# A hybrid mixer re-ordered: sparse attention beside gate projections and delta-rule decay work

### What does this kernel compute?

```python
def hybrid_mixer(u, pos, w_in, w_out, conv_w, a_log, dt_bias, norm_g):
    a_q, a_k, a_v, i_q, i_k, i_w, b_qkv, b_a, b_b, b_z = jnp.split(u @ w_in, EVEN_SPLITS, axis=-1)
    out_a = dsa_attention(...)   # indexer score, top-k keys, softmax with a distance penalty
    out_b = gdn_mixer(b_qkv, b_a, b_b, b_z, conv_w, a_log, dt_bias, norm_g)
    return jnp.concatenate([out_a.astype(u.dtype), out_b], axis=-1) @ w_out

def gdn_mixer(qkv, a, b, z, ...):
    qkv = jax.nn.silu(causal_depthwise_conv(qkv, conv_w))
    q, k = l2_normalize(q), l2_normalize(k)      # per head
    ...
    o = rms_norm(o, norm_g) * jax.nn.silu(z)     # z: the gate

def gated_delta_rule(q, k, v, g, beta):
    gc = jnp.cumsum(to_chunks(g), axis=-1)
    decay = jnp.exp(jnp.where(incl, gc[..., :, None] - gc[..., None, :], -jnp.inf))
    m = jnp.where(strict, jnp.einsum('nbhid,nbhjd->nbhij', kb, kc) * decay, 0.0)
    t_inv = lax.linalg.triangular_solve(eye + m, ...)   # inverse of a unit lower-triangular matrix
    u = t_inv @ vb
    w = t_inv @ (kb * jnp.exp(gc)[..., None])
    attn_intra = jnp.where(incl, jnp.einsum('nbhid,nbhjd->nbhij', qc, kc) * decay, 0.0)
    ...

mod = (cs @ mod_w[layer] + mod_b[layer])         # conditioning columns
```

### Which lines change?

The two value slots of the projection move before the delta rule's six, and the two gate slots move out of the projection: the first is made between the first two score products and the heads' loop, the second in two halves beside heads 0 to 2 (`hyb_product`, `first_gate`, `delta_beside`). The norms of q and k, the spread of the decay rows, the decay matrices (`DEC`) and their exponentials move beside the heads too, on all three engines. The logits and weights of the attention lie in another buffer. After the attention, level 0 of the inverse is no longer three products: its result is identity minus the masked matrix (`GU`) and minus its transpose (`GD`), so PE only transposes. Operands that only the scan needs (`GA`, `KBG`, `VB`, `QG`, `KTOK`) are made between the levels (`operands`), and the transposes of values and keys stand ahead of levels 3 and 5. Of the conditioning items, three each move to the layer normalisations behind three feed-forward phases (`ffn0_end`, `ffn1_end`, `ffn2_end`), two of the mixer's move behind the delta rule's output, and the last phase keeps two. The total stays 72.

```diff
...
-SILU_AT = {10: (0,), 11: (1, 2), 12: (3, 4), 13: (5,)}
+SILU_AT = {11: (0,), 12: (1,), 13: (2, 3, 4, 5)}
...
-HYB_COLS = [0, 256, 512, 768, 1536, 1792, 2120, 2376, 2632, 2888, 3144, 3400, 1024, 1280, 3664, 3920]
+HYB_COLS = [0, 256, 512, 768, 1536, 1792, 1024, 1280, 2120, 2376, 2632, 2888, 3144, 3400, 3664, 3920]
...
-        MODS = {"ffn0": (0, 12, 12), "hyb": (0, 24, 12), "ffn1": (1, 0, 14), "ffn2": (1, 14, 14), "mla": (1, 28, 8)}
+        MODS = {"ffn0": (0, 12, 12), "ffn0_end": (0, 24, 3), "hyb": (0, 27, 9), "ffn1": (1, 0, 14), "ffn1_end": (1, 14, 3),
+                "ffn2": (1, 17, 14), "ffn2_end": (1, 31, 3), "mla": (1, 34, 2)}
...
-        hyb_slots = ["aq", "aq", "ak", "ak", "iq", "iq"] + ["bq"] * 6 + ["av"] * 2 + ["bz"] * 2
+        hyb_slots = ["aq", "aq", "ak", "ak", "iq", "iq"] + ["av"] * 2 + ["bq"] * 6 + ["bz"] * 2
...
+        L_HYB, BZ_AT = len(loads), hyb_slots.index("bz")
...
+        for n, kind in enumerate(hyb_slots):
+            turn = hyb_turn[n]
+            u = plan(f"hy{n}", 5 if kind == "bz" else n % 4, free=("cin_ready", turn) if kind == "bq" else ("bz_silu", turn) if kind == "bz"
+                     else ("hy_copied", 6 + turn if kind == "av" else n + 1))
+            load(A["hyb_in"][n], SLOT, u.full)
...
-        LOG = ar(8768, 2, 2, T)
-        PRB = ar(9792, 2, 2, T)
+        LOG = X[:, 0:4, :].rearrange("p (a b) t -> p a b t", a=2)
+        PRB = X[:, 4:8, :].rearrange("p (a b) t -> p a b t", a=2)
...
+                if 1 in halves:
+                    full(last, f"hy{n}")
+
+            for n in range(2, hyb_slots.index("bz")):
+                if n == 6:
+                    indexer()
+                hyb_product(n)
...
-            for n, name in enumerate(("l2_q", "l2_k")):
-                head_sums(name, L2SQ[:, 4 * n:4 * n + 4], lambda h: ("qk_squared", 1))
-            pe.wait_ge(S("gd_rows_copied"), 1)
-            b = open_bank("gd_cols")
-            for tt in range(TT):
-                last = nc.tensor.transpose(b[:, 4 * tt:4 * tt + 4], GRW[:, tt * P:(tt + 1) * P], IDN[0:4, 0:4])
-            full(last, "gd_cols")
...
-            def attention(tag, heads, score, value, probs, att, beside=None):
+            def attention(tag, heads, score, value, probs, att, beside=None, between=None):
...
+                if between:
+                    between()
...
-            for nm, row in (("g", GRW), ("b", GRB)):
+            def first_gate():
+
+                hyb_product(BZ_AT)
+                pe.wait_ge(S("gd_rows_copied"), 1)
+                b = open_bank("gd_cols")
+                for tt in range(TT):
+                    last = nc.tensor.transpose(b[:, 4 * tt:4 * tt + 4], GRW[:, tt * P:(tt + 1) * P], IDN[0:4, 0:4])
+                full(last, "gd_cols")
...
+            def row_spread(nm, row):
+
...
+
+            def delta_beside(h):
+
+                if h == 0:
+                    for n, name in enumerate(("l2_q", "l2_k")):
+                        head_sums(name, L2SQ[:, 4 * n:4 * n + 4], lambda h: ("qk_squared", 1))
+                if h in (1, 2):
+                    hyb_product(BZ_AT + 1, (h - 1,))
+                if h == 3:
+                    row_spread("g", GRW)
+                if h == 4:
+                    head_spread(("l2s0", "l2s1"), HSEL, RR[0:4, 0:T], ("recip", ROOT["l2_q"]))
+                if h == 6:
+                    head_spread(("l2s2", "l2s3"), HSEL, RR[0:4, T:2 * T], ("recip", ROOT["l2_k"]))
+
+            attention("dsa", 8,
+                      lambda h, qt: (AQ[64 * (h % 2):64 * (h % 2) + 64, h // 2, qt * P:(qt + 1) * P],
+                                     AK[64 * (h % 2):64 * (h % 2) + 64, h // 2, :]),
+                      lambda pair, kb: AV[:, kb, pair * P:(pair + 1) * P], PRB, ATT_T, delta_beside, first_gate)
+
+            row_spread("b", GRB)
...
+                for n in range(2):
...
-                b = open_bank(f"gd_v{n}")
+                pe.wait_ge(S("inv_masked"), n + 1)
+                b = open_bank(f"gx0_{n}")
                 for m in range(4):
...
+                    last = nc.tensor.transpose(b[:, m * P:(m + 1) * P], GOFF[:, 4 * n + m, :], IDN)
+                full(last, f"gx0_{n}")
+            for l in range(1, 7):
+                if l == 3:
+                    values_turned()
+                if l == 5:
+                    keys_turned()
...
+            def gate_silu(n):
+
+                b = full(f"hy{n}").rearrange("p (a t) -> p a t", a=2)
+                a = 2 * (hyb_turn[n] - 1)
+                freed(go(BZ[:, a:a + 2, :], b, ACT.Silu), f"hy{n}")
...
-                if n == 9:
+                if n == 11:
...
-            wait(act, uses["l2_k"].free)
-            go(RR[0:4, :], RR[0:4, :], ACT.Sqrt).then_inc(S("rinv"), 1)
...
+            def delta_beside(h):
+
+                if h == -1:
+                    gate_silu(BZ_AT)
+                if h == 1:
+                    for n, name in enumerate(("l2_q", "l2_k")):
+                        wait(act, uses[name].free)
+                        go(RR[0:4, n * T:(n + 1) * T], RR[0:4, n * T:(n + 1) * T], ACT.Sqrt).then_inc(S("rinv"), 1)
+                if h == 2:
+                    gate_silu(BZ_AT + 1)
+                if h == 3:
+                    for n in range(2):
+                        b = full(f"gd_g{n}")
+                        go(EGR[:, 4 * n:4 * n + 4, :].rearrange("p a t -> p (a t)"), b, ACT.Exp).then_inc(S("egr"), 1)
+                if h == 5:
+                    act.wait_ge(S("dec_arg"), 1)
+                    go(DEC, DEC, ACT.Exp).then_inc(S("dec_exp"), 1)
+                    act.wait_ge(S("kd_arg"), 1)
+                    go(s_kd, s_kd, ACT.Exp).then_inc(S("kd_exp"), 1)
+
+            attention("dsa", 8, LOG, PRB, ATT_T, delta_beside)
...
@@ -2032,16 +2087,18 @@
 
             pool.wait_ge(S("x_ready"), 2)
             mod_loads("ffn0")
+            mod_loads("ffn0_end")
+            mod_loads("hyb", 0, 2)
             pool.wait_ge(S("u_ready"), 5)
...
-            mod_loads("hyb")
+            mod_loads("hyb", 2)
...
-            mod_loads("ffn1")
-            mod_loads("ffn2")
+            for tag in ("ffn1", "ffn1_end", "ffn2", "ffn2_end"):
+                mod_loads(tag)
...
+                if f"{ffn}_end" in MODS:
+                    mods(f"{ffn}_end", 0, MODS[f"{ffn}_end"][2])
...
-            mods("hyb", 0, MODS["hyb"][2])
+            mods("hyb", 0, MODS["hyb"][2] - 2)
...
+            def delta_beside(h):
 
                 if h == 0:
-                    qk_rows()
-                if h not in (3, 5):
-                    return
-                for n in range(h - 3, h - 1):
-                    b = full(f"l2s{n}")
-                    x = flat(QKV[:, 2 * n:2 * n + 2, :])
-                    freed(stt(x, x, float(np.float32(P ** -0.5)), b, M, M) if n < 2 else tt_(x, x, b, M), f"l2s{n}")
+                    b = full("gd_cols")
+                    freed(V.tensor_copy(s_gc, b[:, 0:8]), "gd_cols")
+                if h == 1:
+                    for n, name in enumerate(("l2_q", "l2_k")):
+                        b = full(name)
+                        freed(ts_(RR[0:4, n * T:(n + 1) * T], b[0:4, 0:T], 1.0, M, NORM_EPS, AD), name)
+                if h in (2, 3):
+                    dve.wait_ge(S("rinv"), ROOT["l2_q"] + h - 2)
+                    row = RR[0:4, (h - 2) * T:(h - 1) * T]
+                    V.reciprocal(row, row).then_inc(S("recip"), 1)
+                if h == 4:
+                    gc_pr = s_gc.rearrange("p (t h) -> p h t", t=2)
+                    wait(dve, uses["gd_cols"].free)
+                    for n in range(2):
+                        b = full(f"gd_g{n}")
+                        dve.wait_ge(S("egr"), n + 1)
+                        for m in range(4):
+                            g, tt = 2 * n + m // 2, m % 2
+                            ins = ts_(DEC[:, 4 * n + m, :], b[:, m * P:(m + 1) * P], s_gc[:, 4 * tt + g:4 * tt + g + 1], SU, 0.0,
+                                      ALU.min)
+                        if n:
+                            tell(ins, "dec_arg", 1)
+                        lastc = b.rearrange("p (h t n) -> p h t n", h=2, t=2)[:, :, :, P - 1]
+                        freed(tt_(s_kd[:, 4 * n:4 * n + 4].rearrange("p (h t) -> p h t", h=2), lastc,
+                                  gc_pr[:, 2 * n:2 * n + 2, :], SU), f"gd_g{n}")
+                if h == 6:
+                    dve.wait_ge(S("dec_exp"), 1)
+                    link(tt_(DEC, DEC, over(KCH[:, 7, :], 8), M))
+                if h in (5, 7):
+                    for n in range(h - 5, h - 3):
+                        b = full(f"l2s{n}")
+                        x = flat(QKV[:, 2 * n:2 * n + 2, :])
+                        freed(stt(x, x, float(np.float32(P ** -0.5)), b, M, M) if n < 2 else tt_(x, x, b, M), f"l2s{n}")
...
-            dve.wait_ge(S("tables_in"), 48)
-            dve.wait_ge(S("dec_exp"), 1)
-            link(tt_(DEC, DEC, over(KCH[:, 7, :], 8), M))
```

(165 more changed lines are left out.)

35 lines of the change are left out of this document (1 added, 34 removed).

### What does the profiler show before the change?

One profiled execution on the slowest core, in us unless ns is written; L12 is line 12 of the kernel. 1 busy time (PEld: TensorE's weight loads), 2 busy tenths in 40 slices (PEclk: granted clock), 3 DMA queues, 4 the chain that ended last, 5 costly groups with the idle time before them and its releaser, 6 DMA issues.

```text
span 2355.2 us, 32265 instructions
## 1 busy us (share of the span) xinstructions
PE 2186.5 (93%) x13320; PEld 1646.6 (70%) x13320; DVE 1331.9 (57%) x2487; ACT 317.6 (13%) x610; POOL 214.0 (9%) x264
## 2 busy tenths in 40 slices
PE   6999898989999998799997978999999997999997
PEld 3577753433333333799976858799989995578996
DVE  4667432321111111678856565688869866757774
ACT  2133100111111111100001332000000001340000
POOL 0000021223223232000000000000000000000000
PEclk9999899999999999899997969999999998999998
DMA  9865359989999986466665400475746563413541
GB/s 372 306 234 225 149 200 414 404 339 385 387 389 373 382 344 240 204 241 224 221 247 186 144 0 1 146 265 211 273 160 252 196 221 137 161 65 133 172 156 50
DMA packets 85969, 542.28 MB, mean 230 GB/s; under 512 B 24540, under 2 KB 24796, under 8 KB 33472
## 3 DMA queue, kind: packets, MB, share of 16 engines
q1 hardware_dynamic: 48448, 413.49, 45.8%
q0 software_dynamic: 36656, 124.83, 14.4%
q10 hardware_dynamic: 720, 1.91, 0.2%
HBM read 634.49 MB, written 27.26 MB: 281 GB/s over the span
## 4 chain that ended last, share of the span: by engine, by line
PE 81%; DVE 9%; DMA 8%; issue 1%; ACT 1%; POOL 0%; SPq 0%; DVEq 0%; POOLq 0%; ACTq 0%
PE ps L1187 30%; PE ps L1108 13%; PE ps L1137 6%; PE ps L976 3%; PE ps L1242 3%; PE ps L839 3%; PE ps L1205 3%; PE ps L1337 2%; DMA ring<-in_exp_up,moe_expert_rows 2%; DMA ring<-in_mod_w 2%; PE ps L1087 2%; PE ps L865 1%; DVE ring L2078 1%; DVE ring L2162 1%; PE ps L1550 1%
## 5 line engine op out<-in xcount | busy, mean ns | idle before, releaser
L1187 PEld LDWEIGHTS ps<-h,ring 128*128 128x128 f32 x4480 | 500.9, 192 | 0.2
L1187 PE MATMUL ps<-h,ring 128*128 128x128 f32 x4480 | 500.9, 275 | 0.0
L2078 DVE TENSOR_TENSOR ring<-ring 128x512 f32<-128x512 f32 (+4 forms) x412 | 350.5, 869 | 41.3 <-DMA ring<-moe_rows 22.6
L1108 PE MATMUL ps<-ring,h 128*64 128x512 f32 x1536 | 347.0, 605 | 13.8 <-DMA ring<-in_exp_up,moe_expert_rows 7.2
L1108 PEld LDWEIGHTS ps<-ring,h 128*64 128x64 f32 x1536 | 112.7, 140 | 232.2 <-issue 232.0
L2162 DVE SCALAR_TENSOR_TENSOR ring<-ring,ada_acc 128x1024 f32<-128x1024 f32 x152 | 179.8, 1223 | 51.1 <-DMA ring<-in_mod_w 39.2
L2472 DVE COPY hidden<-ps 128x256 f32<-128x256 f32 x48 | 20.4, 424 | 306.8 <-PE ps L1118 306.8
L1137 PE MATMUL ps<-ring,hidden 128*64 128x512 f32 x768 | 177.1, 603 | 7.2 <-DMA ring<-in_exp_down 4.9
L1187 PE MATMUL ps<-ring 128*128 128x128 f32 x1464 | 166.7, 275 | 0.0
L1187 PEld LDWEIGHTS ps<-ring 128*128 128x128 f32 x1464 | 165.4, 192 | 0.2
L1957 POOL DMA_DIRECT2D ring<-in_mod_w x72 | 38.7, 539 | 1044.6 <-DVE ring L2162 757.5
(11 more groups left out here) (433 smaller groups left out, 2619.3 us busy)
## 6 DMA issues: line engine op xcount, KB each, us to landing
ring<-in_exp_up SPq DMA_DIRECT2D x64, 2048.0 KB, 11.1
ring<-in_mod_w POOLq DMA_DIRECT2D x72, 1024.0 KB, 6.5
ring<-in_exp_down SPq DMA_DIRECT2D x32, 2048.0 KB, 9.8
ring<-in_ffn_gate SPq DMA_DIRECT2D x44, 1024.0 KB, 4.8
ring<-in_ffn_up SPq DMA_DIRECT2D x44, 1024.0 KB, 5.9
ring<-in_ffn_down SPq DMA_DIRECT2D x32, 1024.0 KB, 5.0
ring<-in_ada_late POOLq DMA_DIRECT2D x16, 1024.0 KB, 5.7
ring<-in_hyb_in SPq DMA_DIRECT2D x16, 1024.0 KB, 4.9
```

The costliest lines, as they stand in the source:

```text
L1108: last = mm(b[64 * e:64 * e + 64, :], xt[:, k // 2, k % 2, 64 * e:64 * e + 64], ws[e][:, k, :], start=k == 0, stop=k == KT - 1)
L1187: ins = mm(dst, a[:, kt, :], b[:, kt, :], start=first and n < 2 and kt == 0, stop=last and n > 4 and kt == half - 1)
L2078: return V.tensor_tensor(out_, a, b, op)
```

### What were the times without the change?

| | before |
|---|---|
| time, median of 3 runs | 2350.71 us (2350.44 to 2353.17) |
| profiled execution: time / span | 2356.96 / 2355.2 us |
| PE busy | 2186.5 us (93%) |
| DVE busy | 1331.9 us (57%) |
| ACT busy | 317.6 us (13%) |
| chain that ended last | PE 81%, DVE 9%, DMA 8%, ACT 1% |
| granted TensorE clock, whole span | 0.955 of full |

### What did the forecast say?

The mixer was taken as bound by chains crossing engines, not one busy engine. Terms 16 - 1 + 16 - 4 = 27 us, plus about 2 us in the last attention phase, gave 2322 us, range 2311 to 2337 us.

### Did it help?

Faster: a run takes 0.67% less time than it did.

The kernel takes 2336.69 us (median of 7 runs, 2332.85 to 2349.0) against 2353.17 us before (7 runs beside them, 2349.78 to 2354.87). The ratio is 0.9933, with a 95% interval of 0.9911 to 0.9954: 15.8 us or 0.67% faster (the two medians lie 16.5 us apart). The forecast was 2322 us, 14.7 us too fast; it had 29 us of gain in it.

The account below looks back on a forecast made before the run.

Parts of the forecast that it names:

- Fewer conditioning items free the indexer: Ahead of the indexer: seven items instead of twelve let DVE finish before PE arrives, ending PE's 14.3 us wait; gain 14 us.
- The gate's leaving the projection: Mixer's serial projection: the gate's 13.81 us leave it, so the heads' loop starts some 16 us earlier.
- The heads' loop gets 1 us longer: Heads' loop of 42 us: takes in gate, norms and decay work, about 6 us of DVE, yet lengthens only 1 us.
- PE's work fits if the clock comes back under the denser load: Heads' loop, granted clock 0.67, PE busy 33.79 of 42 us: condition for lengthening the loop by only 1 us.
- ACT's switches: Heads' loop, slower case: at half clock, added PE work and switches of ACT's function stretch it by 25 us.
- From the last head to level 1: Loop's end to level 1 of the inverse, 26 us: about 10 us of work is left there; gain 16 us.
- The moved operands give 4 us back: Levels of the inverse: operands moved between them and PE's transposes cost 4 us of the gain.
- 2 us in the last attention phase: Last attention phase: fewer conditioning items precede the heads, gaining about 2 us.

### Why was the prediction right about the direction and wrong about the size?

The main cause of the measured gain: work was taken from two places where PE waited for DVE, ahead of the indexer (through ACT's relus) and between the last head and level 1 of the inverse. The first is shown by a run. With only the conditioning items put back in front of the indexer, its wait came back (11.8 us, against 1.1), the heads started 12.8 us later, and the kernel took 2349.48 us for 2336.69 (the kernel before took 2354.09 and 2353.17 us beside them), no longer clearly faster than before. The second is read from the traces alone: 12.2 us for 27.2, after the decay work, the norms and the products of level 0 had left that stretch. The main cause of what was missing: the heads' loop, which took up that work, took 47.0 us for 36.4, because PE had 12.4 us more to do in it and only 5.0 us of idle time to do it in. That gave 10.6 us back.

By its terms the forecast was 16 - 1 + 16 - 4 + 2 = 29 us; the same terms measure 16.2 - 10.6 + 15.0 - 2.8 + 0.2 = 18.0 us in the two profiled executions. Of the 11 us that are missing there, 9.6 are the loop's.

Point by point:

- *Fewer conditioning items free the indexer: 14 us.* Right: the score products' stretch fell by 13.9 us. It was also right that this moves the convolution little, because DVE then waits 19.29 us for ACT's exponential. The gate's leaving the projection was to make the heads start about 16 us earlier: 16.2 were measured behind the last down product, and 12.8 of them were gone when the items went back, so what was moved besides the items brings 3.4 there.
- *The heads' loop gets 1 us longer.* Wrong, and the step that failed: "PE's work fits if the clock comes back under the denser load". The added work of PE was given only as "more" than DVE's 6 us. The trace before had a price for it: 6.9 us for a gate slot (two took 13.81), 3.6 for the head sums and 2.0 for the spread of the decay rows, an estimate of 12.5 us from these rows, and 12.4 were measured (31.4 us busy of 36.4 before, 43.8 of 47.0 with the change). Against that stood 5.0 us of idle time, so all hung on the clock, and it came back in one half only. In the first half PE worked without a gap for 24.38 us, and the clock rose from 0.59 to 0.88. In the second half it fell to 0.62, around a wait for DVE's added decay work, and 58 products took 19.45 us of PE. With PE's sums and spreads cut to 32 columns or fewer products the loop took 36.1 us; with them whole and DVE's and ACT's added work cut to 8 columns it took 39.1 us, at a clock of 0.88 in both halves. So with the clock back the loop was still 2.7 us longer than before; the 6.2 us by which the same 58 products ran faster there are the larger part of the miss. The 6.9 us of the second gate slot were not what made the loop long: taken out of it, they shortened it by 0.4 us, since the rest ran at a lower clock. ACT's switches, which the prediction named as a way to a slower kernel, were not it either: 5.1 us more of them left 47.0 us.
- *From the last head to level 1: 16 us.* Right: 15.0 us.
- *The moved operands give 4 us back.* Nearly right: levels 1 to 6 took 2.8 us longer.
- *2 us in the last attention phase.* Wrong, but small: its heads began 1.4 us earlier behind the normalisation (95.4 us for 96.7, counted from its input projection), but all that follows the mixer takes 848.1 us for 848.3.

What stays open is why the clock stayed down. With the loop's code unchanged the loop took 47.0 us in two profiles and 42.2 in the one with the items put back, so part of its length is the clock that happens to be granted, and each of the cut-down kernels was profiled once. The idle time of the second half doesn't explain it: 3.21 us with a clock of 0.62, and 3.51 us with 0.89 where PE's sums and spreads were cut. In that run, and in the one with DVE's and ACT's work cut, the clock fell after the wait for DVE as well but was back within 5 us, and with the items put back it fell ahead of that wait. What makes it fall and how long it stays down, no run shows. How much the exponential behind the fourth delta slot costs was not tried.

The Trainium skill, TensorE: Matmul & The Clock Gate, section "What's actually happening", says that the engine's default state is throttled and that activity releases it, with two levels. On the two levels the trace agrees: eight equal spreads take 1.99 us in the first half of the loop and 3.78 us 17 us later. That activity releases it fits the first half, where the clock came back while PE had no gap, but a PE that was busy 19.45 of 22.66 us did not get it back in the second half. The Trainium skill, ScalarE: Activation LUTs, section "What ACT_TABLE_LOAD costs", gives about 1.28 us for a load of ACT's table and about 1.38 us for a drain that goes with it. The traces here show the 1.28 us each time, and in the heads' loop ACT's next instruction starts within 0.02 us of the load's end, so 1.28 us is what a switch costs here.

### What carries over to other kernels?

Work moved beside a loop is free only where the engine that takes it is idle in the stretch itself: read the busy time of that stretch, and price matmul work, piece by piece from the old trace, at the clock granted there, which may be half. Here 12.4 us of it met 5.0 us of idle time. Work given to another engine beside the loop can cost PE more through the clock of its products than through the wait itself (6.2 us and 1.7 us here), so compare the same count of products in both profiles before blaming the wait. And when a wait is taken away, look which release its consumer needs next: here DVE's wait for an exponential grew from 5.92 to 19.29 us, because the exponential kept its place behind the fourth delta slot.

### What did the runs show of the hardware?

With 6.9 us of products taken out of the first half of the heads' loop, its granted clock went from 0.88 to 0.71: 4.0 us came back as slower products (21.45 us busy, where 24.38 less 6.9 would be 17.5) and 2.7 us as idle time. PE can also work at half clock for long while it is hardly idle: in the second half of the same loop 20.39 of 22.49 us busy at 0.58. And filling 6.9 of a wait of 9.25 us with products left the sums that followed at 6.00 us, as without the filling (5.96; 3.6 at the full clock). In the middle of that loop the clock fell to half around a wait of 1.1 to 1.6 us for DVE: it was back at the full level within 5 us where PE's sums and spreads, or DVE's and ACT's work, were cut, and stayed at half to the loop's end with the change as it stands.
